# Slot lists of a mixture of experts built by one-hot products, expert rows added in memory, last stage in place

### Which function is being tuned?

```python
def layer_norm(x, g, b):
    mu = xf.mean(-1, keepdims=True)
    var = jnp.square(xf - mu).mean(-1, keepdims=True)
    return (xf - mu) * lax.rsqrt(var + LN_EPS) * g + b

def moe_ffn(x, ...):
    eidx, gw = route(xf, router_w, router_bias)      # 2 experts a token, weights w / w.sum()
    ...
    buf_tok = jnp.full((p_len,), n, jnp.int32).at[dest].set(tok_s)
    buf_gate = jnp.zeros((p_len,), x.dtype).at[dest].set(g_s)
    def expert_block(args):
        xb, e = args
        h = jax.nn.silu(xb @ w_gate[e]) * (xb @ w_up[e])
        return h @ w_down[e]
    y = lax.map(expert_block, (xin, blk_e)).reshape(p_len, d) * buf_gate[:, None]
    out = jnp.zeros((n + 1, d), x.dtype).at[buf_tok].add(y)[:n]

x = layer_norm(DN_ALPHA * x + mix, ln1_g, ln1_b)
x = layer_norm(DN_ALPHA * x + moe_ffn(x, ...), ln2_g, ln2_b)
```

### Which lines change?

- `dest_i` is cut into a row (0 to 127) and a block number. VectorE makes for each token and each of its two experts a one-hot row of 128 and a one-hot block of 48, the latter times the token's number and times its weight; TensorE sums 32 products of them in one bank of PSUM. It then holds every slot's token number and weight (`idx_all`, `gate_all`). The one-hot arrays lie in the fifth weight buffer, whose first load waits for the products.
- ScalarE makes the high part of the first four weight pieces.
- `idx` is copied on chip. Empty slots point to 128 spare rows past the tokens.
- x1 is stored twice, in `x1_rows` and in `sum_rows`. ScalarE weighs each block's result as it leaves PSUM (by the weight over ALPHA), and GpSimd issues one indirect transfer a block that adds the rows to `sum_rows` in memory. Each waits until the one before has landed.
- The last stage loads 16 tiles of `sum_rows` in 16 buffers and normalises them in place, with EPS over ALPHA squared.

```diff
-    x1_dram = nc.dram_tensor("x1_rows", (SEQ, D), F32).ap()
-    y_dram = nc.dram_tensor("expert_rows", (NB * P, D), F32).ap()
+    x1_dram = nc.dram_tensor("x1_rows", (SEQ + P, D), F32).ap()
+    acc_dram = nc.dram_tensor("sum_rows", (SEQ + P, D), F32).ap()
     w_dram = nc.dram_tensor("w_in_parts", (2 * NM, P, 2 * WH * P), F32).ap()
-    slot_dram = nc.dram_tensor("slot_token", ((NB + 2) * P, 1), I32).ap()
...
+        SLOT4 = PERSIST + 4 * 2 * WT_N
+        row_hot = [carve(NT, P, at=SLOT4 + n * NT * P) for n in range(2)]
+        blk_hot = [carve(NT, 2, NB, at=SLOT4 + 2 * NT * P + n * NT * 2 * NB) for n in range(2)]
...
+        x6 = [carve(D) for _ in range(NT)]
...
-            for n in range(NSLOT):
+            for n in range(NSLOT - 1):
                 weights(n)
+            sp.wait_ge(S["idx_sum"], 1)
+            weights(NSLOT - 1)
             sp.wait_ge(S["tab_made"], 1)
             for n in range(NSLOT, 3 * NE):
                 slot_free(n)
...
-                sp.dma_start(xr6[u], x1_dram[u * P:(u + 1) * P, :]).then_inc(S[f"x6_in{u}"], 16)
-
...
+            for t in range(NT):
+                sp.dma_start(x6[t], acc_dram[t * P:(t + 1) * P, :]).then_inc(S[f"x6_in{t}"], 16)
+            for t in range(NT):
                 sp.wait_ge(S["p6"], t + 1)
-                sp.dma_start(out[t * P:(t + 1) * P, :], fin[t % R6]).then_inc(S[f"out6{t % R6}"], 16)
...
+                sp.dma_start(out[t * P:(t + 1) * P, :], x6[t]).then_inc(S["out6"], 16)
+            sp.wait_ge(S["out6"], 16 * NT)
 
 
...
             mm.then_inc(S["cum_made"], 1)
-
+            for c in range(2):
+                pe.wait_ge(S["hot_made"], c + 1)
+                for t in range(NT):
+                    mm = pe.matmul(bank[2][:, 0:2 * NB], row_hot[c][:, t, :],
+                                   blk_hot[c][:, t, :, :].rearrange("p a b -> p (a b)"),
+                                   start=(c == 0 and t == 0), stop=(c == 1 and t == NT - 1))
+            mm.then_inc(S["idx_sum"], 1)
...
-            act.wait_ge(S["rows_zero"], 32 * (NB - NBMIN))
+            for n in range(NSLOT - 1):
+                act.wait_ge(S[f"we{n}"], 16)
+                act.activation(w_parts[:, n, WT_N:2 * WT_N], w_in_slot[n], ACT.Copy).then_inc(S["w_high_made"], 1)
...
                 act.activation(h_high[:, :, :].rearrange("p a b -> p (a b)"), bank[4][:], ACT.Copy)
                 act.activation(hTm[:, :, :].rearrange("p a b -> p (a b)"), bank[4][:], ACT.Copy).then_inc(S["ht_out"], 1)
 
-            def rows_out(n, u, stores):
+            def rows_out(n, u):
                 act.wait_ge(S["down_made"], n)
-                act.wait_ge(S[f"ysto{u}"], stores * 16)
                 for m in range(2):
-                    act.activation(yrw[u][:, m * 512:(m + 1) * 512], bank[5 + m][:], ACT.Copy
-                                   ).then_inc(S["y_out" if m else "y_half"], 1)
-                act.wait_ge(S["y_half"], n)
-                act.wait_ge(S["y_out"], n)
-                act.dma_start(y_dram[bass.ds(n * P - 2 * P, P), :], yrw[u]).then_inc(S[f"ysto{u}"], 16)
+                    act.activation(yrw[u][:, m * 512:(m + 1) * 512], bank[5 + m][:], ACT.Copy,
+                                   scale=gate_all[:, bass.ds(n - 2, 1)]).then_inc(S["y_out" if m else "y_half"], 1)
 
             copy_in(0, 0, True)
...
-                act.activation(b6[u][:, 14:15], b6[u][:, 13:14], ACT.Sqrt,
-                               bias=chan[:, CH_EPS:CH_EPS + 1]).then_inc(S["s6_out"], 1)
-
-            def divide(t, u):
+                act.activation(b6[t][:, 14:15], b6[t][:, 13:14], ACT.Sqrt, bias=C(C_EPS2, 1)).then_inc(S["s6_out"], 1)
+
+            def divide(t):
                 act.wait_ge(S["c6"], t + 1)
                 act.wait_ge(S["fin6"], t + 1)
-                act.activation(fin[u], fin[u], ACT.Copy, scale=b6[u][:, 15:16]).then_inc(S["n6"], 1)
-
-            weigh(0, 0, 0)
-            weigh(1, 0, 1)
-            with act.Fori(0, NT // R6 - 1) as tt:
-                for u in range(R6):
-                    deviation(tt * R6 + u, u)
...
+                deviation(t)
+                if t:
+                    divide(t - 1)
+            divide(NT - 1)
 
 
...
 
             ve.wait_ge(S["cum_made"], 1)
...
+            do(ve.tensor_scalar(place_i[:, 0, :, :], dest_i[:, :, :], 127, None, ALU.bitwise_and))
+            do(ve.tensor_scalar(place_i[:, 1, :, :], dest_i[:, :, :], 7, None, ALU.logical_shift_right))
+            for k in range(2):
+                do(ve.tensor_copy(place[k][:, :, :], place_i[:, k, :, :]))
+            row_, blk_ = place
+            for c in range(2):
+                hot = lambda k: blk_hot[c][:, :, k, :]
+                do(ve.tensor_tensor(hot(0), C(C_BIDX, NB)[:, None, :].to_broadcast((P, NT, NB)),
+                                    blk_[:, c, :, None].to_broadcast((P, NT, NB)), ALU.is_equal))
+                do(ve.tensor_tensor(hot(1), hot(0), weight[:, c, :, None].to_broadcast((P, NT, NB)), ALU.mult))
+                do(ve.tensor_tensor(hot(0), hot(0), C(C_TOK, NT)[:, :, None].to_broadcast((P, NT, NB)), ALU.mult))
+                ve.tensor_tensor(row_hot[c][:, :, :], C(C_BIDX, P)[:, None, :].to_broadcast((P, NT, P)),
+                                 row_[:, c, :, None].to_broadcast((P, NT, P)), ALU.is_equal).then_inc(S["hot_made"], 1)
+
+            def low_part(n):
+                s = n % NSLOT
+                ve.wait_ge(S["w_high_made"], n + 1)
+                ve.tensor_tensor(w_parts[:, s, 0:WT_N], w_in_slot[s], w_parts[:, s, WT_N:2 * WT_N].bitcast(F32),
+                                 ALU.subtract).then_inc(S["w_split"], 1)
+
+            low_part(0)
+            ve.wait_ge(S["idx_sum"], 1)
+            do(ve.tensor_scalar(tb1[0][:, 0:NB], bank[2][:, 0:NB], 0.0, C(C_PAD, 1), ALU.is_equal, ALU.mult))
+            ve.scalar_tensor_tensor(idx_all[:, 0:NB], tb1[0][:, 0:NB], -1.0, bank[2][:, 0:NB], ALU.add, ALU.add
+                                    ).then_inc(S["idx_ready"], 1)
+            ve.tensor_copy(gate_all, bank[2][:, NB:2 * NB]).then_inc(S["idx_ready"], 1)
 
             do(ve.tensor_tensor(tb[0][0:1, :, :], incl[0:1, None, :].to_broadcast((1, 64, NE)),
                                 consts[0:1, C_BIDX:C_BIDX + 64, None].to_broadcast((1, 64, NE)), ALU.is_le))
...
             ve.sem_inc(S["tab_made"], 1)
 
 
-            for n in range(3 * NE):
-                s = n % NSLOT
-                raw, low, high = w_in_slot[s], w_parts[:, s, 0:WT_N], w_parts[:, s, WT_N:2 * WT_N]
-                ve.wait_ge(S[f"we{s}"], 16 * (n // NSLOT) + 16)
-                ve.tensor_copy(high, raw).then_inc(S["w_high_made"], 1)
-                ve.wait_ge(S["w_high_made"], n + 1)
-                ve.tensor_tensor(low, raw, high.bitcast(F32), ALU.subtract).then_inc(S["w_split"], 1)
-
-            base6 = BASE + V_STEPS[0]
...
-
-                st = b6[u]
-                ve.wait_ge(S["w6"], t + 1)
-                step(ve.scalar_tensor_tensor(ya[u], yb[u], dest_w[:, 1, bass.ds(t, 1)], ya[u], ALU.mult, ALU.add))
-                need6(steps + 1)
-                ve.wait_ge(S[f"x6_in{u}"], 16 * tt + 16)
-                ve.scalar_tensor_tensor(ya[u], xr6[u], ALPHA, ya[u], ALU.mult, ALU.add).then_inc(S["r6"], 1)
-                ve.wait_ge(S["r6"], t + 1)
-                step(ve.bn_stats(st[:, 0:6], ya[u][:, 0:512]))
-                step(ve.bn_stats(st[:, 6:12], ya[u][:, 512:1024]))
-                need6(steps + 3)
-                ve.sem_inc(S["stats6"], 1)
+            for n in range(1, 3 * NE):
+                if n >= NSLOT - 1:
+                    s = n % NSLOT
+                    ve.wait_ge(S[f"we{s}"], 16 * (n // NSLOT) + 16)
+                    ve.tensor_copy(w_parts[:, s, WT_N:2 * WT_N], w_in_slot[s]).then_inc(S["w_high_made"], 1)
+                low_part(n)
+
+            ve.wait_ge(S["l2_in"], 32)
+
+            def statistics(t):
+                st = b6[t]
+                ve.wait_ge(S[f"x6_in{t}"], 16)
+                step(ve.bn_stats(st[:, 0:6], x6[t][:, 0:512]))
+                q = step(ve.bn_stats(st[:, 6:12], x6[t][:, 512:1024]))
+                need(q)
                 ve.bn_aggr(st[:, 12:14], st[:, 0:12]).then_inc(S["s6_in"], 1)
 
-            def centre(t, tt, u):
-
-                st = b6[u]
+            def centre(t):
+                st = b6[t]
                 ve.wait_ge(S["s6_in"], t + 1)
-                ve.wait_ge(S[f"out6{u}"], 16 * tt + 16)
-                ve.scalar_tensor_tensor(fin[u], ya[u], st[:, 12:13], ln2_g, ALU.subtract, ALU.mult).then_inc(S["c6"], 1)
+                ve.scalar_tensor_tensor(x6[t], x6[t], st[:, 12:13], ln2_g, ALU.subtract, ALU.mult).then_inc(S["c6"], 1)
                 ve.wait_ge(S["s6_out"], t + 1)
                 ve.reciprocal(st[:, 15:16], st[:, 14:15]).then_inc(S["fin6"], 1)
 
-            gather_sum(0, 0, 0, 0)
-            with ve.Fori(0, NT // R6 - 1) as tt:
-                for u in range(R6):
-                    t = tt * R6 + u
```

(126 more changed lines are left out.)

76 lines of the change are left out of this document (23 added, 53 removed).

### Where does the old version spend its time?

The page is one execution under the profiler, slowest core; times in us unless marked ns, Lnnn a source line. Parts: engine busy times, 40 slices in busy tenths (PEclk is TensorE's granted clock), DMA queues, the critical chain, the costliest instruction groups (busy, mean ns, idle before and its releaser), DMA issues.

```text
span 2286.5 us, 30338 instructions
## 1 busy us (share of the span) xinstructions
PE 1932.4 (85%) x10218; PEld 1610.3 (70%) x10236; DVE 1330.2 (58%) x1755; ACT 646.3 (28%) x1349; POOL 712.9 (31%) x476
## 2 busy tenths in 40 slices
PE   7699999989999999998999405987899999999700
PEld 6487878788888787776888304865788888888600
DVE  2969595934676767656444550678864134441098
ACT  3130303024444444443111101221232222322243
POOL 4340101000111112112000184555455444554366
PEclk9899999988999999999999657998999999999855
DMA  7587555421000000003222502566644435552386
GB/s 264 182 284 278 172 188 176 156 103 38 1 1 1 1 1 1 1 1 106 80 74 75 202 0 92 195 265 257 263 170 173 143 116 182 190 182 68 116 287 240
DMA packets 68911, 304.41 MB, mean 133 GB/s; under 512 B 10160, under 2 KB 10288, under 8 KB 62160
## 3 DMA queue, kind: packets, MB, share of 16 engines
q1 hardware_dynamic: 44976, 225.88, 27.5%
q0 software_dynamic: 18080, 56.28, 7.6%
q10 hardware_dynamic: 5760, 20.97, 2.3%
HBM read 240.15 MB, written 62.96 MB: 133 GB/s over the span
## 4 chain that ended last, share of the span: by engine, by line
PE 70%; DVE 16%; DMA 5%; issue 4%; POOL 3%; ACT 2%; POOLq 0%; DVEq 0%; SPq 0%; ACTq 0%
PE bank L825 19%; PE bank L844 9%; PE bank L760 8%; DVE at L1254 6%; PE bank L706 6%; PE bank L670 4%; PE bank L687 4%; PE bank L572 3%; PE bank L573 3%; PE bank L576 3%; POOL slot_token L1758 3%; DMA at<-in_w_exp 2%; PE bank L811 1%; PE bank L560 1%; PE bank L777 1%
## 5 line engine op out<-in xcount | busy, mean ns | idle before, releaser
L825 PE MATMUL bank<-at,at 128*128 x1920 | 469.3, 401 | 35.9 <-DVE at L1647 31.6
L825 PEld LDWEIGHTS bank<-at,at 128*128 128x128 f32 x1920 | 368.3, 194 | 116.0 <-issue 38.8
L1645 DVE CAST at<-at 128x4096 fp32r<-128x4096 f32 x48 | 139.1, 2898 | 369.1 <-DMA at<-in_w_exp 368.9
L1647 DVE TENSOR_TENSOR at<-at,at 128x4096 fp32r<-128x4096 f32 x48 | 243.9, 5080 | 1.7
L844 PE MATMUL bank<-at,at 128*128 x960 | 226.2, 392 | 4.2 <-POOL at L1781 4.2
L1409 DVE COPY at<-bank 128x512 f32<-128x512 f32 (+1 forms) x211 | 142.9, 677 | 141.7 <-PE bank L687 141.7
L572 PE MATMUL bank<-at,at 128*128 128x512 f32 x512 | 212.3, 415 | 8.3 <-DMA at<-w_in_parts 4.5
L844 PEld LDWEIGHTS bank<-at,at 128*128 128x128 f32 x960 | 181.1, 189 | 42.8 <-issue 5.2
L706 PE MATMUL bank<-at,at 128*128 128x65 f32 x1648 | 207.5, 268 | 0.0
L573 PE MATMUL bank<-at,at 128*128 128x512 f32 x512 | 202.1, 395 | 0.0
L576 PE MATMUL bank<-at,at 128*128 128x512 f32 x512 | 202.0, 394 | 0.0
(11 more groups left out here) (250 smaller groups left out, 2734.1 us busy)
## 6 DMA issues: line engine op xcount, KB each, us to landing
at<-in_w_exp SPq DMA_DIRECT2D x48, 2048.0 KB, 9.6
at<-w_in_parts SPq DMA_DIRECT2D x96, 512.0 KB, 3.3
expert_rows<-at ACTq DMA_DIRECT2D x40, 512.0 KB, 3.8
w_in_parts<-at SPq DMA_DIRECT2D x32, 512.0 KB, 4.2
at<-in_xT SPq DMA_DIRECT2D x8, 1024.0 KB, 8.2
at<-in_w_in SPq DMA_DIRECT2D x32, 256.0 KB, 3.6
expert_rows<-at POOLq DMA_DIRECT2D x32, 256.0 KB, 7.2
at<-in_x SPq DMA_DIRECT2D x16, 512.0 KB, 3.5
```

The costliest lines, as they stand in the source:

```text
L825: mm = pe.matmul(ps[:], x_[:, k, :], part(slot, at + k * DE, DE), start=(k == 0 and n == 0), stop=(k == KD - 1 and n == 2))
L1647: ve.tensor_tensor(low, raw, high.bitcast(F32), ALU.subtract).then_inc(S["w_split"], 1)
```

### What were the times without the change?

| | before |
|---|---|
| time, median of 3 runs | 2317.0 us (2307.59 to 2319.59) |
| the profiled execution's own time | 2288.23 us |
| its span | 2286.5 us |
| mean granted TensorE clock | 0.92 of full speed |
| busy share: TensorE matmul, VectorE, ScalarE, GpSimd | 85%, 58%, 28%, 31% |
| the chain that ended last: TensorE, VectorE, DMA, GpSimd | 70%, 16%, 5%, 3% of the span |
| 1600 to 2100 us: TensorE busy, clock, DMA share | 493.19 of 500 us, 0.99, 0.47 |
| 2200 to 2286 us: VectorE, GpSimd, ScalarE busy, DMA share | 75.68, 59.73, 30.35 of 86 us, 0.77 |

### What was predicted before the run?

TensorE was taken to idle from routing to first expert product and in the last stage, and to be the bound between. 57 + 48 less 5 is 100 us, so 2217 us, range 2190 to 2248 us.

### Faster or slower?

The kernel now needs 4.0% less time.

| | before | after |
|---|---|---|
| time, median | 2312.3 us (2292.91 to 2319.59, 4 runs) | 2212.57 us (2205.5 to 2228.33, 4 runs) |
| ratio, 95% interval | | 0.9602 (0.9554 to 0.965) |
| the profiled execution's time, its span | 2288.23, 2286.5 us | 2217.43, 2215.6 us |
| mean granted clock over the span | 0.92 | 0.936 |

The change makes the kernel faster, by 100 us between these medians. The two profiled executions lie only 71 us apart, because that of before was one of the quickest of its kernel and that of after was not. In a second series the same kernel took 2217.47 us against 2297.91 us before, a ratio of 0.9633 (0.9533 to 0.9733), which is 80 us. The ratios are estimated, with their intervals, over the fast runs alone, so they are not quite the quotients of the medians.

The account below looks back on a forecast made before the run.

Parts of the forecast that it names:

- The lists: Complete slots to first expert product: one-hot operations and products, about 30 us in place of 92, gain 62, 5 taken off.
- The last stage: Last result's store to the end: VectorE's tile falls from about 6.8 to 3.5 us, gain about 48 us.
- The blocks: Expert blocks: TensorE bound, GpSimd's second indirect issue of about 2 us fits its idle time; no change beyond 5 us.

Follow-up runs that it names:

- the repeat: The changed kernel once more, unedited, for a second sample of the stretches: 2217.47 us.

### Why was the prediction right in the sum and wrong in one step?

**The main cause, stated first.** The kernel went from 2312.3 to 2212.57 us (ratio 0.9602, interval 0.9554 to 0.965) because two stretches in which TensorE stood idle became shorter. From the routing to the first expert product the trace has 56.0 us in place of 113.3, since 32 indirect stores and the reading back of the slot list gave way to one-hot products. The last stage has 73.0 us in place of 125.4, since a tile takes 3.3 us in place of 6.8. The first was 56.0 to 56.4 us in all seven traces with the new lists, the second 72.5 to 73.0 us in the four that add the full rows. With the lists alone the kernel took 2245.44 us against 2297.91, and of the gains only the first was there. A quarter to a third of the two gains was given back in the expert blocks: 763.1 us before, and 790 to 797 us in three traces with the changed blocks as they are.

**The lists: right in kind, 5 us short.** Of the 92 us from the complete slots to the first product the prediction left 30, a gain of 62 us; 34.7 us were left, and the stretch lost 57.3 us. That 57 is also the net figure of the prediction is luck: it had taken off 5 us for VectorE's weight splits beside the first blocks, a cost in another stretch. The one-hot operations, put at 11 us, took 10.4, although the pace from which they were estimated (0.42 us for 256 elements) gives 14 us for their 8704 elements; VectorE needed 2.29 us for 2048 elements, not 3.4. The products behind them, put at 5 us, took 5.1: the whole of them took 10.2 us, the first half of it at a granted clock of 0.50 (1.2 GHz), but half ran beside the one-hot operations. Missing in the sum was the gathering of the first rows. From the last of these products to the landing of the rows were 9.5 us, where 7 us stood for reading the sums and the tables. The transposes and the split, put at 7 us, took 8.8, since the split of the tokens' rows, 2.4 us undisturbed, lasted 4.8 us beside VectorE.

**The last stage: right in size, incomplete in its bound.** The prediction counted VectorE's operations, 3.5 us a tile, and a gain of 48 us; it was 3.3 us a tile and 52.4 us. But it named VectorE alone. GpSimd's bias addition takes 3.3 us a tile there, against 2.3 us in the last tile, where it is undisturbed, and VectorE's centring rose from 1.23 to 1.88 us beside it.

**The blocks: wrong, and this is the step that failed.** The prediction expected no change beyond 5 us, and the blocks lost 27 to 34 us; the argument was that GpSimd idled longer in a block than its second indirect issue takes, and that the add has a whole block to land. The second half held: the adds land in 8.8 us (median) of a block's 17.7, and the longest took 17.0. The first half took an average for a schedule. Of the 3.3 us a block that GpSimd idled ahead of its indirect issue, 2.9 were the wait for the list itself, and the average does not show the blocks in which VectorE splits two weight pieces in a row. In one of these GpSimd had 1.7 us free in 25 us. VectorE's operations of 2.3 and 4.4 us held up its instructions, whatever their own size: the copy of one number a partition took 4.38 us in place of 0.18, an indirect issue 5.96 in place of 1.0. On the same lane each block now has a second copy and the indirect add more, and a first copy in place of the transfer of the list. That put the low part of the hidden rows behind TensorE's need, 22.3 us in 5 waits where it had been 4.2. The Trainium skill, "SBUF — State Buffer", section Terms, says that VectorE and GpSimd compete for one pair of ports, that an instruction holds it for its whole length, and that the one left out is blocked altogether. By that rule a copy of any size costs what is left of VectorE's operation, and the trace agrees (4.38 us under one of 4.43 us); the issue of 5.96 us lasted longer than that, through the end of one VectorE operation and the whole of the next.

Four runs bear on this. With the lists alone, that is without the adds, the blocks took 765.5 us and TensorE waited 4.2 us for the hidden rows, in place of 22.3. With adds that moved 8 numbers a row in place of 1024 the blocks took 803.8 us and that wait 30.9, so bytes are not what costs. With the lists alone and every result stored three times they took 773.5 us, with 5.5 us on that wait: 1 MB more a block adds up to 13 us of waiting, most of it for weights. Moving the add behind the low part of the hidden rows changed nothing, 792.7 us: the wait went over to the low part of the next block's rows, 33.8 us in 14 waits. So 18 of the 25 to 32 us between the lists alone and the whole change are GpSimd's lane, through the instructions of the adds. The rest, 1 to 10 us more of waiting for split weights and 3 to 6 us in which TensorE was busy longer, stays open. That VectorE's splits are what makes the lane late is read from the timeline and was not tried by a run.

**Ahead of routing: no step of the prediction.** The first trace of after shows 11.5 us more there than the trace of before. A second trace of the same program shows 1284.8 us, as before. Two things that differ between executions explain the range of 1285 to 1321 us over the eight traces: GpSimd is held up in the first chunk of the projection or it is not (11 us), and TensorE's clock is halved for a while at the end of the attention stage or it is not (10 to 25 us).

**The total.** The prediction was 2217 us; 2212.57 and, in the second series, 2217.47 us were measured. That it came so near is in part luck. A gain of 100 us was forecast, while the stretches show 76 to 82 us (57 and 52 or 53 less 27 to 34) and the second series 80 us. Its base, the first median of before, was 2317.0 us, while the second series had 2297.91; the miss in the blocks and the high base cancel. In the first series the medians do lie 100 us apart, but the four times of before spread over 27 us. How often GpSimd is held up in the projection with and without the change is left open; the traces are too few for it.

### What carries over to other kernels?

Before work is moved onto GpSimd, look in the timeline at what VectorE does in those very microseconds: an instruction of 0.2 us costs several when it meets long VectorE operations, and a free share in the average says nothing. When a wait is moved off one consumer, look where the same lane is needed next; reordering an overfull lane only changes who waits. Split each trace at points that both kernels have: sums that agree can hide a stretch that gave back a quarter of the gain, and a stretch that the change does not touch tells how far executions differ.

### What did the hardware show that was not expected?

The hold-up of GpSimd can last through many VectorE instructions. In the first trace of after, between 65 and 95 us, VectorE ran 46 of its operations without a gap while GpSimd's subtraction stood, and in its repeat GpSimd got its turn between them. L1696 is the subtraction, the low part of the projection's weights, and a row with x3 holds three of them. GpSimd in after (timeline):

```profile
65.02 33.45 POOL L1696 TENSOR_TENSOR at<-at,at 128x512 fp32r<-128x512 f32 x3 [4.51 <-ACT at L930]
```

and in the repeat:

```profile
63.62 1.46 POOL L1696 TENSOR_TENSOR at<-at,at 128x512 fp32r<-128x512 f32 x1 [2.87 <-ACT at L930]
66.05 1.40 POOL L1696 TENSOR_TENSOR at<-at,at 128x512 fp32r<-128x512 f32 x1 [0.97 <-ACT at L930]
```

VectorE from 65 to 95 us, by line, in after (count, busy us, mean ns), and then in the repeat:

```profile
L1241 DVE SCALAR_TENSOR_TENSOR at<-at,at,at 128x512 f32<-128x512 f32 x46 | 30.5, 732 | 0.0
```

```profile
L1241 DVE SCALAR_TENSOR_TENSOR at<-at,at,at 128x512 f32<-128x512 f32 x29 | 31.6, 1165 | 0.0
```

VectorE gains what GpSimd loses, and TensorE waits 32.1 us at once for it; the net price, by the repeat, is 11 us. Of the eight traces five have such a hold-up (32 to 37 us) and three have none, with the same program in both groups.

The granted clock between 900 and 1040 us, in a stage that was the same code in all eight kernels, was 1.00 in four traces and 0.94, 0.94, 0.92 and 0.86 in the others, with TensorE busy about 135.5 of the 140 us in all. The lower means are one stretch at 0.50, that is at 1.2 in place of 2.4 GHz: about 17 us from 1017 and 1019 us on in the two with 0.94, about 51 us from 1017 us on with 0.92 and from 1001 us on with 0.86. TensorE was busy 8.5 of the 10 us before the clock fell and all the time that it was low; the first trace of after has 8.5 of 10 us at the same place (1007 to 1017 us) and kept its 1.00. It is worth 10 to 25 us: without a hold-up routing began at 1285 us where the clock stayed up and at 1305 us with the 51 us at half of it, with a hold-up at 1296 and 1298 us against 1307, 1309 and 1321 us.

An indirect add of 128 rows of 4 KB into memory lands in 8.8 us (median) in the blocks of after, a gather of the same size in 4.4 us; in the repeat it is 8.0 and 4.5 us. The gathers of before took 6.4 us.
